# Loads and output weights around the seam between the HGRN stage and the second layer

### What does this kernel compute?

```python
def odd_mix(p, v_g, w_s, b_s, conv_w, w_out):          # second layer
    u, v, g_c, b_gate, c_gate, h_d, g_d = p            # columns of modulate(x) @ w_in
    u = gelu(u)
    v = rms_norm(gelu(v), v_g)
    s = einsum('gts,bcsgd->bctgd', w_s, chunks_of_128(v)) + b_s.T[:, :, None]
    o_c = u * s * silu(g_c)
    o_d = b_gate * short_conv(c_gate * h_d, conv_w) * silu(g_d)
    return concatenate([o_c, o_d]) @ w_out

def modulate(t, gain, shift, scale):
    return rms_norm(t, gain) * (1 + scale) + shift

# each layer: x = x + gate * (y @ w_out)
# first layer: y = [attention heads * silu | HGRN heads * silu], 2048 tokens x 1024
```

### What was edited?

The loads of the second layer's constants lose their transposed forms: `w_s`, `b_s` and `conv_w` are laid out on the host as [128, 512] and [128, 16], so that three transposing loads become plain ones and one load serves `bsT` and `cwT`. The x tiles and the modulation rows `bc1` (shift and scale) are issued ahead of the wait for the last `fin`, into memory that the HGRN stage leaves earlier; `xs`, `c_gu` and `c_sg` take the old places. The transposes of w_s on TensorE stand one tile later. The eight weight products on VectorE stand at other steps: 3 at the start of step 22, 3 at the start of step 23, and 2 after the last step, where before they were 2 at the end of each of steps 20 to 23.

```diff
--- before.py
+++ after.py
@@ -637,11 +637,14 @@
         for b in range(1, 5):
             yield "gate", h, b
     for s in range(N_PAIRS + 6):
+        if engine == "dve" and N_PAIRS + 2 <= s < N_PAIRS + 4:
+            for c in range(3):
+                yield "wo", 3 * (s - N_PAIRS - 2) + c, 0
         for name, late in HGRN_STEP[engine]:
             yield from step_events(name, s - late)
-        if engine == "dve" and s >= N_PAIRS:
-            for c in range(2 * (s - N_PAIRS), min(2 * (s - N_PAIRS) + 2, 8)):
-                yield "wo", c, 0
+    if engine == "dve":
+        for c in (6, 7):
+            yield "wo", c, 0
 
 
 class HgrnUses:
@@ -1114,7 +1117,7 @@
         for t in range(N_TILES + 3):
             if t < N_TILES:
                 self.o[t] = [bk.ring(ALL8), bk.ring(ALL8)]
-            if t == 1:
+            if t == 2:
                 self.w = bk.ring(ALL8)
             if 0 <= t - 3:
                 self.s[t - 3] = bk.ring(ALL8)
@@ -1145,18 +1148,19 @@
 
 def sp_tail(k):
     sp, w, s = k.sp, k.w["sp"], k.s
-    hgrn_uses(k.bk["sp"])
+    uh = hgrn_uses(k.bk["sp"])
     us, uc = TailUses(k.bk["sp"]), ConvUses(k.bk["sp"])
-    w.wait_ge(s["fin"], 16)
+    w.wait_ge(s["kg"], 2 * N_PAIRS)
     for t in range(2):
         sp.dma_start(out=k.o_xt[t], in_=k.x_d[t * 128:(t + 1) * 128, :]).then_inc(s["oxt%d" % t], 16)
+    for u in uh.of["U", N_PAIRS - 1, 8]:
+        w.wait_ge(s["full%d" % u.bank], u.full)
+    sp.dma_start(out=k.bc1, in_=k.mods_d[0, D:3 * D].partition_broadcast(128)).then_inc(s["bc1"], 16)
+    w.wait_ge(s["fin"], 16)
+    sp.dma_start(out=k.wsF, in_=k.ws_d.rearrange("t (g s) -> t g s", g=4)).then_inc(s["cconst"], 16)
+    sp.dma_start(out=k.tailc, in_=k.tailc_d).then_inc(s["cconst"], 16)
+    sp.dma_start(out=k.vgS, in_=k.vg_d.partition_broadcast(128)).then_inc(s["cconst"], 16)
     sp.dma_start(out=k.gate_bc[1], in_=k.mods_d[0, 3 * D:4 * D].partition_broadcast(128)).then_inc(s["gate_bc"], 16)
-    sp.dma_start(out=k.bc1, in_=k.mods_d[0, D:3 * D].partition_broadcast(128)).then_inc(s["bc1"], 16)
-    sp.dma_start(out=k.wsF, in_=k.ws_d.rearrange("g t s -> t g s")).then_inc(s["cconst"], 16)
-    sp.dma_start(out=k.bsT, in_=k.bs_d.rearrange("g t -> t g"), allow_slow_non_contiguous=True).then_inc(s["cconst"], 16)
-    sp.dma_start(out=k.vgS, in_=k.vg_d.partition_broadcast(128)).then_inc(s["cconst"], 16)
-    for t in range(3):
-        sp.dma_start(out=k.cwT[:, :, t], in_=k.cw_d[t].rearrange("(j p) -> p j", p=128), allow_slow_non_contiguous=True).then_inc(s["cw"], 16)
     for t in range(N_TILES):
         for u in us.o[t]:
             w.wait_ge(s["free%d" % u.bank], u.after)
@@ -1347,8 +1351,7 @@
             w.wait_ge(s["xs"], t + 1)
             pool.tensor_tensor(out=k.xm[t % 2], in0=k.xs[t % 2], in1=k.bc1[:, 0:D], op=ALU.add).then_inc(s["xm"], 1)
         if t == N_TILES - 1:
-            for u in us.o[t]:
-                w.wait_ge(s["free%d" % u.bank], u.after)
+            w.wait_ge(s["xm"], N_TILES)
             load_wD(k, 1)
         if 0 <= t - 2:
             i = t - 2
@@ -1406,7 +1409,7 @@
 def act_conv(k):
     act, w, s = k.act, k.w["act"], k.s
     us = ConvUses(k.bk["act"])
-    w.wait_ge(s["cw"], 48)
+    w.wait_ge(s["cconst"], 48)
     for n in range(17):
         if n < 16:
             u = us.of[n, 1]
@@ -1592,9 +1595,9 @@
 
     AR.top = P_TOP
     k.h1 = AR.bf16(8, SEQ)
-    k.bc1 = AR.f32(2 * D)
+    k.c_gu, k.c_sg = [AR.f32(512) for _ in range(2)], [AR.f32(512) for _ in range(2)]
     XT = AR.top
-    k.o_xt = [AR.f32(D) for _ in range(2)]
+    k.xs = [AR.f32(D) for _ in range(2)]
     wD0 = AR.bf16(4, 8, 128)
     assert AR.top <= WB
     AR.top = XT
@@ -1612,17 +1615,20 @@
 
     AR.top = Z
     k.xnew = [AR.f32(D) for _ in range(3)]
-    k.xs = [AR.f32(D) for _ in range(2)]
+    k.o_xt = [AR.f32(D) for _ in range(2)]
     k.xm = [AR.bf16(D) for _ in range(2)]
-    k.c_gu = [AR.f32(512) for _ in range(2)]
-    k.c_sg = [AR.f32(512) for _ in range(2)]
+    k.bc1 = AR.f32(2 * D)
     k.c_gv = [AR.f32(512) for _ in range(2)]
     k.c_vn = [AR.bf16(512) for _ in range(2)]
     k.c_y = [AR.bf16(512) for _ in range(2)]
     AR.f32(16)
     CONV = AR.top
-    k.wsT, k.vgS, k.bsT, k.mhalf = AR.bf16(4, 128), AR.f32(512), AR.f32(4), AR.f32(1)
-    k.c_st, k.t_stat, k.cwT = AR.f32(16, 4), AR.f32(3, 16), AR.f32(4, 3)
+    k.wsT, k.vgS, k.mhalf = AR.bf16(4, 128), AR.f32(512), AR.f32(1)
+    TC = AR.top
+    k.bsT, k.cwT = AR.f32(4), AR.f32(4, 3)
+    AR.top = TC
+    k.tailc = AR.f32(16)
+    k.c_st, k.t_stat = AR.f32(16, 4), AR.f32(3, 16)
     k.wsF = AR.f32(4, 128)
     AR.top -= 512
     k.d_csb = [AR.f32(512) for _ in range(2)]
@@ -1710,9 +1716,8 @@
     k.owD_d = din("odd_w_D", [4, 128, 4 * 8 * 128])
     k.owout_d = din("odd_w_out", [D, D])
     k.vg_d = din("v_gain", [512])
-    k.ws_d = din("w_s", [4, 128, 128])
-    k.bs_d = din("b_s", [4, 128])
-    k.cw_d = din("conv_w", [3, 512])
+    k.ws_d = din("w_s", [128, 512])
+    k.tailc_d = din("tailc", [128, 16])
     k.cs_d = din("cos_sin", [128, 16, 64])
     k.tri_d = din("tri", [128, 2, 128])
     k.smask_d = din("smask", [128, 512])
@@ -1777,7 +1782,8 @@
         ada_w=f(ada_w), even_w_A=f(ewin[:, 0:2048]), even_w_B=ewB, even_w_V=rows(ewin[:, 2560:3072]), even_w_G=rows(ewin[:, 4096:4608]), even_w_out=f(even_w_out)[0],
         rows=np.concatenate([f(ada_b)[0, 0:2 * D], f(norm_gain)[0]]),
         lb_logits=f(hgrn_lb_logits), hgrn_g=f(hgrn_norm_gain)[0], odd_w_C=owC, odd_w_D=owD, odd_w_out=f(odd_w_out)[0],
-        v_gain=f(gmlp_v_gain)[0], w_s=f(gmlp_w_s)[0], b_s=f(gmlp_b_s)[0], conv_w=f(conv_w)[0])
+        v_gain=f(gmlp_v_gain)[0], w_s=f(f(gmlp_w_s)[0].transpose(1, 0, 2).reshape(128, 512)),
+        tailc=f(np.concatenate([f(gmlp_b_s)[0].T, f(conv_w)[0].reshape(3, 4, 128).transpose(2, 1, 0).reshape(128, 12)], axis=1)))
     const = dict(_consts())
     ident = const.pop("identF")
     later = np.concatenate([f(ada_b)[0, 2 * D:3 * D], f(ada_b)[1], f(norm_gain)[1]])
```

### What did one profiled run look like?

One profiled execution on the slowest core, in us unless ns is written; L12 is line 12 of the kernel. 1 busy time (PEld: TensorE's weight loads), 2 busy tenths in 40 slices (PEclk: granted clock), 3 DMA queues, 4 the chain that ended last, 5 costly groups with the idle time before them and its releaser, 6 DMA issues.

```text
span 1214.2 us, 21806 instructions; the slowest of 8 cores (1206.2 to 1214.2 us)
## 1 busy us (share of the span) xinstructions
PE 1006.0 (83%) x7453; PEld 532.2 (44%) x7453; DVE 684.1 (56%) x1500; ACT 668.7 (55%) x973; POOL 503.1 (41%) x475
## 2 busy tenths in 40 slices
PE   1589998999999999997476675734599997899998
PEld 0235554565556555443244343422244443344443
DVE  3349886234433443004998999896266664355443
ACT  1146666999999998346567585752144443222200
POOL 2269995111111110103677768685255554123100
PEclk9899999999999999998698797966699998899999
DMA  9971210400000000316250512037833334320168
GB/s 201 163 150 53 70 35 1 70 2 1 2 16 2 2 1 2 52 10 79 36 68 13 74 23 36 2 96 165 208 104 104 105 106 120 70 70 19 70 211 274
DMA packets 47150, 87.65 MB, mean 72 GB/s; under 512 B 6816, under 2 KB 32064, under 8 KB 45888
## 3 DMA queue, kind: packets, MB, share of 16 engines
q0 software_dynamic: 26544, 29.36, 17.3%
q1 hardware_dynamic: 20496, 56.89, 15.1%
HBM read 98.81 MB, written 16.79 MB: 95 GB/s over the span
## 4 chain that ended last, share of the span: by engine, by line
PE 60%; DVE 15%; DMA 9%; issue 8%; ACT 5%; POOL 3%; DVEq 1%; another core or an unknown queue 0%; SPq 0%; ACTq 0%; POOLq 0%
PE psum L477 13%; PE psum L1391 9%; PE psum L441 7%; PE psum L1225 7%; DMA arena<-ada_w 5%; PE psum L1400 3%; PE psum L732 3%; PE psum L741 2%; PE psum L285 2%; DVE arena L1000 2%; PE psum L288 2%; PE psum L299 2%; PE psum L760 2%; DVE arena L1329 2%; PE psum L293 2%
## 5 line engine op out<-in xcount | busy, mean ns | idle before, releaser
L492 ACT ACTIVATE arena<-psum 128x1024 bf16<-128x1024 f32 x288 | 265.9, 1103 | 7.9 <-PE psum L477 7.9
L477 PE MATMUL psum<-arena 128*128 128x129 bf16 x2304 | 183.0, 221 | 8.2 <-DVE arena L510 6.0
L477 PEld LDWEIGHTS psum<-arena 128*128 128x128 bf16 x2304 | 130.8, 98 | 76.5 <-issue 61.5
L441 PE MATMUL psum<-arena 64*128 64x512 bf16 x576 | 112.1, 387 | 2.8 <-ACT arena L492 1.6
L1391 PE MATMUL psum<-arena 128*128 128x512 bf16 x512 | 112.9, 384 | 0.0
L548 POOL TENSOR_TENSOR arena<-arena 128x4 f32<-128x4 f32 x16 | 16.1, 1008 | 218.2 <-DVE arena L532 218.2
L1097 POOL TENSOR_TENSOR arena<-arena 128x512 bf16<-128x512 f32 x64 | 83.3, 1321 | 32.3 <-DVE arena L1000 32.3
L1225 PE MATMUL psum<-arena 128*128 128x512 bf16 x384 | 88.0, 387 | 0.0
L796 PE MATMUL psum<-arena 64*128 64x128 bf16 x288 | 18.2, 259 | 75.6 <-DVE arena L1000 64.2
L752 PE MATMUL psum<-arena 128*128 128x512 bf16 (+1 forms) x320 | 77.2, 405 | 4.2 <-ACT arena L912 2.0
L1391 PEld LDWEIGHTS psum<-arena 128*128 128x128 bf16 x512 | 50.7, 99 | 61.9 <-issue 3.0
(11 more groups left out here) (188 smaller groups left out, 1981.1 us busy)
## 6 DMA issues: line engine op xcount, KB each, us to landing
arena<-x SPq DMA_DIRECT2D x32, 512.0 KB, 4.9
out<-arena SPq DMA_DIRECT2D x32, 512.0 KB, 5.6
arena<-ada_w POOLq DMA_DIRECT2D x16, 512.0 KB, 7.8
arena<-out SPq DMA_DIRECT2D x16, 512.0 KB, 6.3
arena<-ada_w POOLq DMA_DIRECT2D x4, 1024.0 KB, 31.9
arena<-even_w_A POOLq DMA_DIRECT2D x4, 1024.0 KB, 57.9
arena<-even_w_out SPq DMA_DIRECT2D x8, 512.0 KB, 6.3
arena<-odd_w_D POOLq DMA_DIRECT2D x4, 1024.0 KB, 12.5
```

The source lines that it names most:

```text
L441: mm = pe.matmul(k.bank(3 + 2 * (g % 2) + m), lhsT=k.qkT[rows, 4 + b // 4, j * 128:(j + 1) * 128], rhs=k.qkT[rows, b // 4, q0:q0 + 512], s ...
L477: mm = pe.matmul(acc_of(k, m, t)[:, 0:129], lhsT=k.Et[g % 3][:, m * 512 + t * 128:m * 512 + (t + 1) * 128], rhs=k.vaug[:, j, b // 4, 0:129 ...
L492: e = act.activation(out=k.Et[g % 3], in_=k.psum[:, 3 + 2 * (g % 2):5 + 2 * (g % 2), :].rearrange("p b n -> p (b n)"), func=AF.Exp)
```

### How fast was the old version?

| what | value |
|---|---|
| time, median of 3 runs | 1216.77 us (1212.29 to 1284.48) |
| the profiled execution, its own time | 1215.21 us |
| its span on the slowest core | 1214.2 us (cores 1206.2 to 1214.2) |
| TensorE (PE) busy | 1006.0 us, 83% |
| VectorE (DVE) busy | 684.1 us, 56% |
| ScalarE (ACT) busy | 668.7 us, 55% |
| GpSimd (POOL) busy | 503.1 us, 41% |

### What happened to the run time?

The edit saved 0.59% of the run time.

The changed kernel took 1206.83 us as the median of 10 runs, against 1213.26 us of the kernel before in the same comparison. The ratio is 0.9941, with a 95% interval of 0.9925 to 0.9957: 7.2 us faster (0.0059 x 1213.26), between 5.2 and 9.1. The experiments were timed in comparisons of their own, against the kernel before in the same comparison: 1209.44 us was its median for the first four.

The account below looks back on a forecast made before the run. The prediction took the seam to be bound by one late load, neither by TensorE nor by bytes. Its terms, 10.1 + 1 + 2.6 - 1, gave about 13 us of gain and a forecast of 1203 us, from 1195 to 1210.

Parts of the forecast that it names:

- The wait at the seam: Between HGRN stage and second layer's input work: VectorE's wait from 860.0 for the modulation rows should go, 10.1 us.
- a late landing of the modulation rows: At the seam: SyncE reaches the rows near 845 with about 3 MB queued, landing after 860; 1 us taken off.
- The weight products: End of the HGRN stage: moving VectorE's products wins 3.6 us at the last state updates, costs perhaps 1, 2.6 net.
- its second term: Three products ahead of the last normalisations in the HGRN stage would cost perhaps 1 us.
- The clock: After the seam: with a shorter idle TensorE may keep its clock, 16 matmuls in 4.6 us against 5.65, 1 us.
- Every tile after this is bound by TensorE, so the shift should last to the end: Behind the seam: TensorE bounds all later tiles, so the whole gain of about 13 us should stay.
- The rival: First output tile: last two weight slices land near 863, it stands still 12 us, about 1218 us; no separate chance given.

Follow-up runs that it names:

- the first four: Weight products alone moved in the kernel before; in the changed kernel, products put back, bulk loads issued later, transposed constants: ratios 1.0006, 0.9930, 0.9937, 0.9964.

### Why was the prediction right, and where its sum was off?

The kernel became 7.2 us faster (ratio 0.9941, interval 0.9925 to 0.9957; medians 1213.26 and 1206.83 us). The main cause is that the modulation rows and the first x tiles are asked for before the output projection starts. The rows are asked for 3.8 us before it instead of 1.5 us after, and they land in 11.5 us instead of 16.6 (why sooner was not separated), so the wait of VectorE for these rows shrank: tile 0's modulation came 9.4 us after the start of the output projection instead of 18.2 on the mean of the cores, and the first projection of the new layer 19.5 instead of 28.7. Three runs leave it as the cause: with the weight products put back and the early loads kept the kernel took 1200.8 us against 1209.44 (ratio 0.9930); with the products alone moved the ratio was 1.0006; with the plain constants alone the wait stayed at 18.1 us. Not run were the early loads with all else as before, and the later transposes of w_s by themselves. The latter had little to win at this place: from tile 0's modulation to its own transposes it was 4.3 us before and 3.9 after, on the mean.

The prediction gave 1203 us, from 1195 to 1210, and 92% for a change within 2%; that direction and class came true, and the time of 1206.83 us lies in the range. Its gain of about 13 us was near twice the measured one. That the time misses by only 3.8 us is in part luck: the forecast started from 1216.77 us, the median of three executions, and the same kernel took 1213.26 us in the comparison, from where a gain of 13 us would give about 1200. Term by term:

- The wait at the seam was put at 10.1 us less 1 us for a late landing of the modulation rows. Measured were 8.8 us (18.2 to 9.4), so this step was right. It had SyncE reach the rows once six of the eight weight slices are asked for; in the order of issue all eight stand ahead of them, but the eighth waits for the fifth product, as it said, and its time near 845 came out (844.19 on the slowest core). The mean hides that on two of the eight cores, the slowest among them, the modulation came 12.2 and 12.4 us after the start of the output projection and not 8.1 to 9.1, and the metric is the slowest core. With the gate row and the first conv weights moved out of the seam no core was above 9.4 us, and with the weight products put back none above 8.6.
- The weight products were put at 2.6 us net, 3.6 us won and 1 us lost. This step failed in its second term. The forecast looked only at VectorE's own queue and saw 1 us lost there. What three products in a row really hold up is GpSimd: its last two state copies took 5.42 us beside three products and 3.16 us beside one, and the output projection waits for them. 2.5 us were won ahead of the last state update and 2.0 lost behind it with the products alone moved, and the time did not change. The move has a second price: the loads queue behind the weight slices, and with the products put back the rows were asked for 6.0 us ahead of the output projection and not 3.8.
- The clock was put at 1 us won by a shorter pause. Little of it came: the third tile's matmuls took 5.36 us on the slowest core after the change and 5.65 before, where 4.6 was forecast, and from tile 0's transposes to the first projection it was 6.2 us on the mean in both kernels. TensorE's wait of 7.4 us on the slowest core was still long enough for the clock to fall (granted 0.50, which is 1.2 GHz, from 864 to 868 us on that core).
- "Every tile after this is bound by TensorE, so the shift should last to the end" was the other step that failed. The third x tile now landed among the gate row, the conv weights and two stores, VectorE waited up to 6.7 us for it, TensorE then stood still for up to 3.4 us, and the clock fell again. That gave back 1.6 us on the mean and about 3.5 us on three of the eight cores, whose stretch to the conv stage took 164.8 us instead of 161.2. With the gate row and the conv weights moved away these three took 162.1 us, as the mean of all did, still 0.9 above the kernel before; with the weight products put back, and these loads in place, it was 161.6. The ratios of 0.9937 and 0.9930 can't be told from 0.9941, so how much of the time hangs on this is open.
- The rival, that the last weight slices would land near 863 us and stop the first output tile, did not happen: VectorE waited 2.1 us for the last slice on the slowest core, and the matmuls of the first two output tiles ran through in 8.73 us there, against 9.12 us before.

The sum that the runs give is 9.2 us won at the seam, 1.6 us given back behind it, and none from the products: 7.6 us on the mean of the cores, against 7.2 us measured. So close an agreement is more than such sums can promise: with the products alone moved they gave 2.3 us at a ratio of 1.0006, and with the products put back in the changed kernel 10.7 us where the ratio says 8.5. The plain constants have a part in it that the prediction gave no number: with the transposed loads in the changed order the ratio was 0.9964, so about 3 us (0.9964 less 0.9941, of 1209 us) of the gain may need them; the intervals overlap by 0.0007, and the two ratios come from different comparisons. Alone they brought the seam nothing. They keep SyncE free to ask for the third x tile: 6.1 us after the start of the output projection and not 14.5, on the mean.

### What carries over to other kernels?

Ask what each load at a seam waits for in the issuing queue, and put in front of a stage's last wait every load whose buffer is already free: here a change of order behind that wait moved about 2.6 us, moving ahead of it 9.2. Then add up the bytes that now land together, and look for the next load in line, for it becomes the next wait, at first on some of the cores only. When work of VectorE with two inputs in SBUF is moved, look at what GpSimd does in the new place and who waits for it, not only at VectorE's own queue.

### What did the runs show of the hardware?

- Two GpSimd copies of 128 x 512 took 3.16 us beside one VectorE product with two SBUF inputs and 5.42 us beside three of them, with the engines starting within 0.04 us of each other.
- Small transposed loads cost the issuer: 6 KB in 1536 pieces kept SyncE 6.43 us in issue, and the second load behind 2 KB in 512 pieces was 7.25 us in issue, while a 1 MB load issued into a queue with room took 0.33 us.
- The same 1 MB load took from 4.5 us (first in the queue, core 5) to 17.5 us to land, and in one execution of the changed kernel 7.9 us on core 0 and 15.9 us on core 3.
- A pause of TensorE of 3.35 us within steady work was enough for the granted clock to leave 2.4 GHz (mean 0.77 and then 0.80 in two stretches of 4 us), and so were 2.2 and 3.0 us on two other cores; five cores that paused for 1.1 to 1.5 us stayed at 1.00. The stretch to the conv stage took 164.7 to 164.9 us on the three and 161.1 to 161.9 on the five.
